# The second selection of a product-key router over 112 candidate sums in place of 256

## The chip, the cores and the metric

The kernel runs on one core of a Trainium2 chip. The metric is the device time of one execution in microseconds (us). In what follows DVE is VectorE, ACT is ScalarE, PE is TensorE, POOL is GpSimd and SP is the engine that only issues transfers here.

## The reference

Two layers work on 512 tokens of width 1024. Each layer has a token mixer (three head groups: sliding-window attention, a state-space model, latent attention) and a product-key expert layer (PEER). Only the expert layer's routing is touched:

```python
q = (hf @ wq).reshape(T, PEER_HEADS, 2, PEER_DKEY // 2)
scores = jnp.einsum('thjd,hjkd->thjk', q, subkeys).astype(jnp.float32)
top_s, top_i = lax.top_k(scores, PEER_TOPK)            # best 16 of 128, for each of the two sides
cand = top_s[:, :, 0, :, None] + top_s[:, :, 1, None, :]   # 16 x 16 sums
best_s, best_c = lax.top_k(cand.reshape(T, PEER_HEADS, PEER_TOPK * PEER_TOPK), PEER_TOPK)
i1 = jnp.take_along_axis(top_i[:, :, 0], best_c // PEER_TOPK, axis=-1)
i2 = jnp.take_along_axis(top_i[:, :, 1], best_c % PEER_TOPK, axis=-1)
experts = i1 * PEER_KEYS + i2
gates = softmax(best_s)
# per token 8 heads x 16 experts: gelu(x . u[expert]) * gate weights the row v[expert], and the rows are summed
```

Both lists of 16 are sorted. A sum of place a of the first list and place b of the second has at least (a+1)(b+1)-1 sums that are no smaller, so only pairs with (a+1)(b+1) <= 16 can be among the best 16.

## The kernel before, in words

The 512 tokens are four tiles of 128 (one token on each partition), and with two layers there are eight tile passes, numbered j or k from 0 to 7. For each pass there are two kinds of work, on every engine interleaved in one program order:

- The **background** of tile j: norm, projections, mixer, output projection, second norm, and `route(j)`. Its weights come in chunks of 1 MB through SP into a buffer of two slots, `WB`.
- The **pairs** of tile k: 128 expert rows of 8 KB for each token (u and v together, so 1 MB for the 128 tokens), fetched by POOL with indirect transfers into a ring of ten buffers. Two rows make one pair, 64 pairs one tile. DVE multiplies each row's u half with `H2` and sums it (L1629), and multiplies by the gate (L1632); ACT computes the gelu weight and a diagonal matrix (L1189 to L1204); PE multiplies the v halves into PSUM (L870), and that frees the two ring buffers for the next gathers.

The interleaving is fixed when the program is built. Each step of the background has a due time counted in pairs (`at(j, step)`, `route_clock(j)`), and after each pair an engine takes the background steps that have come due. Tile j+1's background runs beside tile j's pairs, with a period of 64 pairs. The routing of tile j+1 starts some 10 pairs before tile j's last pair and goes on some 11 pairs into tile j+1's. At the turn DVE also does `sides` (L1636) and `finish` (L1643, L1644) for the tile that has ended, and then the first norm and the state-space steps of tile j+2 (L1361 to L1396).

`route(j)` is on DVE. Each of eight heads has two calls of `top16` on 128 scores, then the sums `CA` (L1600), then `top16` on `CA` (L1603). `top16` is MAX8, FIND_INDEX8 (`max_index`), MATCH_REPLACE8 (`match_replace`), MAX8, FIND_INDEX8; the last two kinds each come with a short MATCH_VALUE_LOAD. Their lines are L1538, L1540 and L1543. After every second head `batch(g)` turns the 32 places found into expert numbers: it splits each place into a row and a column (L1556, L1557, L1559), looks both up by comparing with 0..15, multiplying and summing (L1568, L1571, L1574), and writes `IDX` (L1578), for which POOL's gathers wait. Almost every DVE operation of the routing waits for the one before it by the semaphore `route_step`.

Of the kernel before, what the change touches and what calls it, by code (L numbers as in the profile page):

```python
# [9 lines left out]
ALU = mybir.AluOpType  # L10
# [6 lines left out]
P = 128  # L17
# [23 lines left out]
TOPK = 16  # L41
SLOTS = PH * TOPK
BATCH = 2
BATCHES = PH // BATCH
LOT = SLOTS // BATCHES
PAIRS = SLOTS // 2
# [158 lines left out]
def build(nc, a, out):  # L205
    outer = ExitStack()
    with outer:
# [5 lines left out]
        def place(name, shape, dt=F32, offset=None):  # L213
            nonlocal top
            size = -(-4 * math.prod(shape[1:]) // 32) * 32
            if offset is None:
                offset = top
                top += size
            assert offset + size <= CEILING, (name, offset, size)
            return nc.alloc_sbuf_tensor_at(name, shape, dt, offset=offset)  # L220
# [45 lines left out]
        base = top  # L266
# [28 lines left out]
        B1 = place("B1", [P, PH, TOPK], offset=base + 11264)  # L295
        BC = place("BC", [P, PH, TOPK], U32, offset=base + 11776)
        EQ = place("EQ", [P, LOT, TOPK], offset=base + 12288)
        CA = place("CA", [P, TOPK, TOPK], offset=base + 16384)
        B2 = place("B2", [P, 2, LOT], U32, offset=base + 17408)
        B2f = place("B2f", [P, 2, LOT], offset=base + 17920)  # L300
        EX = place("EX", [P, 2, LOT], offset=base + 18432)
# [921 lines left out]
        def dve_program(dve):  # L1223
# [292 lines left out]
            def route(j):  # L1516
# [5 lines left out]
                def step(ins):  # L1522
                    nonlocal routed
                    routed += 1
                    ins.then_inc(route_step, 1)
# [9 lines left out]
                def top16(values, tops, places):  # L1535
                    for half in range(2):
                        part = slice(8 * half, 8 * half + 8)
                        step(dve.max(tops[:, part], values))  # L1538
                        dve.wait_ge(route_step, routed)
                        step(dve.max_index(places[:, part], tops[:, part], values))  # L1540
                        if half == 0:
                            dve.wait_ge(route_step, routed)
                            step(dve.match_replace(values, tops[:, part], values, LOWEST))  # L1543
                            dve.wait_ge(route_step, routed)

                def batch(g):
                    nonlocal now, batched
                    mine = slice(BATCH * g, BATCH * (g + 1))
                    gate = GATE[:, j % 2, g * LOT:(g + 1) * LOT].rearrange("p (h s) -> p h s", s=TOPK)
                    dve.wait_ge(route_step, routed)  # L1550
                    dve.tensor_tensor(gate, B1[:, mine, :], B1[:, mine, 0:1].to_broadcast([P, BATCH, TOPK]),
                                      ALU.subtract).then_inc(g_in, 1)
                    bc = BC[:, mine, :].rearrange("p h s -> p (h s)")
                    both = slice(2 * BATCH * g, 2 * BATCH * (g + 1))
                    step(dve.tensor_copy(I1f[:, both, :], I1[:, both, :]))
                    step(dve.tensor_scalar(B2[:, 0, :], bc, 4, None, ALU.logical_shift_right))  # L1556
                    step(dve.tensor_scalar(B2[:, 1, :], bc, 15, None, ALU.bitwise_and))  # L1557
                    dve.wait_ge(route_step, routed)
                    step(dve.tensor_copy(B2f[:, :, :], B2[:, :, :]))  # L1559
                    i4 = I1f[:, both, :].rearrange("p (h j) k -> p h j k", j=2)  # L1560
                    eq4 = EQ[:, :, :].rearrange("p (h s) k -> p h s k", h=BATCH)
                    lst = CPK[:, CP_LIST:CP_LIST + TOPK]
                    for i in range(2):
                        now += 0.7
                        yield now
                        next_norm()
                        dve.wait_ge(route_step, routed)
                        step(dve.tensor_tensor(EQ[:, :, :], B2f[:, i, :].unsqueeze(2).to_broadcast([P, LOT, TOPK]),  # L1568
                                               lst.unsqueeze(1).to_broadcast([P, LOT, TOPK]), ALU.is_equal))
                        dve.wait_ge(route_step, routed)  # L1570
                        step(dve.tensor_tensor(eq4, eq4, i4[:, :, i, :].unsqueeze(2).to_broadcast([P, BATCH, TOPK, TOPK]),  # L1571
                                               ALU.mult))
                        dve.wait_ge(route_step, routed)
                        step(dve.tensor_reduce(EX[:, i, :], EQ[:, :, :], AX.X, ALU.add))  # L1574
                    dve.wait_ge(route_step, routed)
                    step(dve.scalar_tensor_tensor(EX[:, 0, :], EX[:, 0, :], float(KEYS), EX[:, 1, :], ALU.mult, ALU.add))
                    dve.wait_ge(route_step, routed)
                    dve.tensor_scalar(IDX[:, j % 2, g * LOT:(g + 1) * LOT], EX[:, 0, :], float(l * EXPERTS), None,  # L1578
                                      ALU.add).then_inc(idx_done, 1)
                    dve.wait_ge(g_exp, BATCHES * j + g + 1)  # L1580
                    step(dve.tensor_reduce(SU[:, :], gate, AX.X, ALU.add))
                    dve.wait_ge(route_step, routed)
                    step(dve.reciprocal(SU[:, :], SU[:, :]))
                    dve.wait_ge(route_step, routed)
                    step(dve.scalar_tensor_tensor(gate, gate, 0.5 / GELU_T,
                                                  SU[:, :].unsqueeze(2).to_broadcast([P, BATCH, TOPK]), ALU.mult, ALU.mult))
                    batched += 1

                for h in range(PH):
                    now = heads[h]  # L1590
                    yield now
                    next_norm()
                    dve.wait_ge(s_ev, PH * j + h + 1)
                    for side in range(2):
                        top16(SC[:, 2 * h + side, :], T1[:, 2 * h + side, :], I1[:, 2 * h + side, :])
                        now += 0.65
                        yield now
                        next_norm()
                    dve.wait_ge(route_step, routed)
                    step(dve.tensor_tensor(CA[:, :, :], T1[:, 2 * h, :].unsqueeze(2).to_broadcast([P, TOPK, TOPK]),  # L1600
                                           T1[:, 2 * h + 1, :].unsqueeze(1).to_broadcast([P, TOPK, TOPK]), ALU.add))
                    dve.wait_ge(route_step, routed)
                    top16(CA[:, :, :].rearrange("p a b -> p (a b)"), B1[:, h, :], BC[:, h, :])  # L1603
                    if h % BATCH == BATCH - 1:
                        now = batches[h // BATCH]
                        yield now
                        next_norm()
                        yield from batch(h // BATCH)
# [144 lines left out]
```

## Time and profile before

| | |
|---|---|
| median of 3 runs | 3413.34 us (3412.1 to 3415.62) |
| the profiled execution's own time | 3416.53 us |
| its span (first to last instruction) | 3414.7 us |
| DVE busy | 2322.2 us, 68% |
| PE busy | 2378.4 us, 70% |
| ACT busy | 1451.5 us, 43% |
| POOL busy | 1145.8 us, 34% |
| data moved | 1336.96 MB, mean 392 GB/s |

The profile is of one execution. Busy time of an engine is a sum over stages in which different things set the pace, so the table says little by itself; the stretches have to be looked at one by one.

### The profile page before, as it was taken

The page shows a single profiled execution, that of the slowest core. Times are in us where ns is not written, and L with a number is a line of the kernel's source. Part 1 is how long each engine was busy: PE and PEld are TensorE (multiplying, and loading weights), DVE is VectorE, ACT ScalarE, POOL GpSimd, SP SyncE. Part 2 cuts the span into 40 slices and gives each one's busy share as a digit, 9 for nine tenths or more (in the row PEclk, how much of TensorE's full clock was granted, in tenths as well). Part 3 has the DMA queues.
Part 4 walks back from the last instruction along what each step waited for, and adds up shares of the span by engine and source line. Part 5 has one row for each costly group of instructions (what it writes and reads, how often), then busy time and mean ns, then how long its engine had stood idle before and what let it go on. Part 6 is the DMA issues. An engine that isn't in the chain of part 4 may idle for free.

```text
span 3414.7 us, 45187 instructions
## 1 busy us (share of the span) xinstructions
PE 2378.4 (70%) x15444; PEld 1167.3 (34%) x15444; DVE 2322.2 (68%) x6119; ACT 1451.5 (43%) x4684; POOL 1145.8 (34%) x1028
## 2 busy tenths in 40 slices
PE   7866877668775767757867577766777577775555
PEld 4552434323441434413334143432434233341111
DVE  4269645796568866787457975579666886579554
ACT  2314543345533455334443345434553345533443
POOL 0013333234433334333333334423343234333442
PEclk9787888778986888878888788987898788886777
DMA  6569999999999999999999999998999999999997
GB/s 245 216 262 390 420 421 420 415 363 420 421 419 391 389 420 388 418 372 408 420 421 419 350 421 421 419 419 345 420 420 420 387 379 420 420 419 370 422 421 331
DMA packets 206171, 1336.96 MB, mean 392 GB/s; under 512 B 24349, under 2 KB 38605, under 8 KB 51318
## 3 DMA queue, kind: packets, MB, share of 16 engines
q0 software_dynamic: 147456, 1073.81, 76.7%
q1 hardware_dynamic: 58486, 260.28, 19.1%
q8 instruction: 122, 2.00, 0.2%
q14 instruction: 107, 0.88, 0.1%
HBM read 1325.59 MB, written 10.70 MB: 391 GB/s over the span
## 4 chain that ended last, share of the span: by engine, by line
DMA 40%; DVE 26%; PE 22%; ACT 5%; issue 4%; POOL 2%; SPq 0%; POOLq 0%; ACTq 0%; DVEq 0%
DMA ringbuf<-in_p_uv,IDX 34%; DVE ringbuf L1629 11%; PE PS L870 9%; DMA WB<-in_p_wi 5%; PE PS L651 4%; POOL ringbuf L534 2%; PE PS L837 2%; PE PS L806 2%; DVE I L1540 2%; ACT v_th L1192 1%; DVE BC L1540 1%; DVE T L1538 1%; ACT DIAG L1204 1%; DVE B L1538 1%; ACT v_w L1197 1%
## 5 line engine op out<-in xcount | busy, mean ns | idle before, releaser
L870 PE MATMUL PS<-ringbuf,DIAG 64*64 64x512 f32 x8192 | 1305.9, 766 | 864.2 <-ACT DIAG L1204 818.2
L534 POOL DMA_INDIRECT ringbuf<-in_p_uv,IDX x1024 | 1145.6, 1119 | 2235.0 <-PE PS L870 1844.7
L1629 DVE SCALAR_TENSOR_TENSOR ringbuf<-ringbuf,H 128x1024 f32<-128x1024 f32 x1024 | 1233.9, 1222 | 739.5 <-DMA ringbuf<-in_p_uv,IDX 736.7
L870 PEld LDWEIGHTS PS<-ringbuf,DIAG 64*64 64x64 f32 x8192 | 314.7, 159 | 1578.6 <-ACT DIAG L1204 1088.6
L1189 ACT ACTIVATE v_sq<-v_y 128x2 f32<-128x2 f32 x512 | 103.9, 203 | 1485.7 <-DVE ringbuf L1629 1485.4
L1197 ACT ACTIVATE v_w<-v_th,v_g 128x1 f32<-128x1 f32 x1024 | 340.7, 380 | 47.9 <-ACT v_th L1192 0.4
L1192 ACT ACTIVATE v_th<-v_sq,v_y 128x1 f32<-128x1 f32 x1024 | 340.4, 379 | 17.2
L1204 ACT ACTIVATE DIAG<-fold,v_w 128x64 f32<-128x64 f32 x1024 | 300.5, 340 | 19.3 <-PE PS L870 2.6
L837 PEld LDWEIGHTS PS<-HT,WB 128*128 128x128 f32 x1856 | 218.7, 197 | 62.6 <-issue 59.2
L837 PE MATMUL PS<-HT,WB 128*128 128x128 f32 x1856 | 229.5, 283 | 0.8 <-DMA WB<-in_p_wq 0.8
L651 PE MATMUL PS<-WB,HT 128*128 128x256 f32 (+2 forms) x816 | 181.0, 378 | 41.3 <-DMA WB<-in_p_wi 41.3
L651 PEld LDWEIGHTS PS<-WB,HT 128*128 128x128 f32 x816 | 148.9, 200 | 102.8 <-DMA WB<-in_p_wi 65.8
L806 PE MATMUL PS<-WB,HT 128*128 128x256 f32 x480 | 114.1, 392 | 22.6 <-DMA WB<-in_p_wo 19.8
L806 PEld LDWEIGHTS PS<-WB,HT 128*128 128x128 f32 x480 | 91.1, 194 | 58.1 <-DMA WB<-in_p_wo 30.3
L1478 DVE CUSTOM_DVE_ANT_0 PB<-PS,BM 128x128 f32<-128x128 f32 (+3 forms) x96 | 47.1, 491 | 90.6 <-PE PS L730 77.0
L1632 DVE TENSOR_TENSOR v_g<-v_y,GATE 128x2 f32<-128x2 f32 x512 | 82.3, 161 | 17.7
L1538 DVE MAX8 T<-SC 128x8 f32<-128x128 f32 x256 | 74.1, 289 | 16.9 <-ACT SC L1143 12.5
L1629 DVE DVE_READ_ACCUMULATOR ringbuf<-ringbuf,H 128x1 f32 x1024 | 84.2, 82 | 0.0
L1540 DVE FIND_INDEX8 I<-T,SC 128x8 uint32<-128x128 f32 x256 | 73.0, 285 | 0.0
L1101 ACT ACTIVATE PB<-PB,NMX 128x128 f32<-128x128 f32 (+3 forms) x96 | 52.9, 551 | 36.5 <-DVE NMX L1478 36.3
L738 PE MATMUL PS<-CPK,PB 128*128 128x128 f32 x240 | 49.9, 308 | 16.1 <-ACT PT L1090 15.0
L1538 DVE MAX8 B<-CA 128x8 f32<-128x256 f32 x128 | 54.8, 428 | 4.4
(276 smaller groups left out, 2216.9 us busy)
## 6 DMA issues: line engine op xcount, KB each, us to landing
WB<-in_p_wq SPq DMA_DIRECT2D x58, 1024.0 KB, 10.4
WB<-in_p_wi SPq DMA_DIRECT2D x37, 1024.0 KB, 11.3
WB<-in_p_ada SPq DMA_DIRECT2D x35, 1024.0 KB, 10.4
WB<-in_p_wo SPq DMA_DIRECT2D x30, 1024.0 KB, 9.5
ringbuf<-in_p_uv,IDX POOLq DMA_INDIRECT x1024, 17.5
WF<-in_p_ada SPq DMA_DIRECT2D x13, 1024.0 KB, 8.1
WB<-in_p_wi SPq DMA_DIRECT2D x14, 768.0 KB, 8.9
SKT<-in_p_sk SPq DMA_DIRECT2D x64, 128.0 KB, 9.5
```

The lines of the kernel that those rows point to most:

```text
L534: pool.indirect_dma_start(out=ring[n % RING], out_offset=None, in_=table, in_offset=bass.IndirectOffsetOnAxis(ap=IDX[:, k % 2, s:s + 1], a ...
L651: last = pe.matmul(PS[:, 4 + i % 2, 0:w], HT[:, k, :], weights(n)[:, k * w:(k + 1) * w], start=(k == 0), stop=(k == KD - 1))
L806: last = pe.matmul(PS[:, 6 + i % 2, 0:WIDE], HT[:, k, :], weights(n)[:, k * WIDE:(k + 1) * WIDE], start=(k == 0), stop=(k == KD - 1))
L837: last = pe.matmul(PS[:, 4 + i % 2, h * P:(h + 1) * P], weights(n)[:, k * WIDE + h * P:k * WIDE + (h + 1) * P], HT[:, k, :], start=(k == 0 ...
L870: mm = pe.matmul(PS[half:half + HALF, 2 * c + r, :], DIAG[r * HALF:(r + 1) * HALF, (n + q) % DIAGS, :], row[r * HALF:(r + 1) * HALF, D + c ...
L1189: act.activation(SQY[:, b, :], Y[:, b, :], ACT.Square, scale=GELU_S / GELU_T).then_inc(squared, 1)
L1192: th = link.mark(act.activation(TH[:, b, q:q + 1], SQY[:, b, q:q + 1], ACT.Tanh, scale=Y[:, b, q:q + 1], bias=Y[:, b, q:q + 1]))
L1197: w = link.mark(act.activation(W[:, b, q:q + 1], TH[:, b, q:q + 1], ACT.Identity, scale=G[:, b, q:q + 1], bias=G[:, b, q:q + 1]))
L1204: act.activation(DIAG[:, n % DIAGS, :], fold[:, :], ACT.Copy, scale=W[:, b, q:q + 1])\
L1538: step(dve.max(tops[:, part], values))
L1540: step(dve.max_index(places[:, part], tops[:, part], values))
L1629: dve.scalar_tensor_tensor(row, row, GELU_T, H2[:, k % 2, :], ALU.mult, ALU.mult, accum_out=Y[:, b, q:q + 1]).then_inc(dotted, 1)
```

## The change

`CA` holds 112 sums in place of 256: rows 0 to 3 of the 16x16 table in full (64 sums), and of rows 4 to 15 only the first four columns (48 sums). It is written by two operations in place of one, and `top16` runs over 112 columns. The place p that is found is turned back in `batch`: the row is max(p >> 4, (p >> 2) - 12), and the column is p - min(16 row, 4 row + 48). This takes one more cast (of the places, into `EX`) and four more operations on 32 columns, each of which waits for the one before.

```diff
+STEEP = 4
+STAIR = STEEP * TOPK + (TOPK - STEEP) * STEEP
...
-        CA = place("CA", [P, TOPK, TOPK], offset=base + 16384)
+        CA = place("CA", [P, STAIR], offset=base + 16384)
...
                     step(dve.tensor_scalar(B2[:, 0, :], bc, 4, None, ALU.logical_shift_right))
-                    step(dve.tensor_scalar(B2[:, 1, :], bc, 15, None, ALU.bitwise_and))
+                    step(dve.tensor_scalar(B2[:, 1, :], bc, 2, None, ALU.logical_shift_right))
+                    step(dve.tensor_copy(EX[:, 0, :], bc))
                     dve.wait_ge(route_step, routed)
                     step(dve.tensor_copy(B2f[:, :, :], B2[:, :, :]))
+                    dve.wait_ge(route_step, routed)
+                    step(dve.scalar_tensor_tensor(B2f[:, 0, :], B2f[:, 1, :], float(3 * STEEP), B2f[:, 0, :],
+                                                  ALU.subtract, ALU.max))
+                    dve.wait_ge(route_step, routed)
+                    step(dve.tensor_scalar(B2f[:, 1, :], B2f[:, 0, :], float(STEEP), float(STEEP * (TOPK - STEEP)),
+                                           ALU.mult, ALU.add))
+                    dve.wait_ge(route_step, routed)
+                    step(dve.scalar_tensor_tensor(B2f[:, 1, :], B2f[:, 0, :], float(TOPK), B2f[:, 1, :], ALU.mult, ALU.min))
+                    dve.wait_ge(route_step, routed)
+                    step(dve.tensor_tensor(B2f[:, 1, :], EX[:, 0, :], B2f[:, 1, :], ALU.subtract))
...
-                    step(dve.tensor_tensor(CA[:, :, :], T1[:, 2 * h, :].unsqueeze(2).to_broadcast([P, TOPK, TOPK]),
-                                           T1[:, 2 * h + 1, :].unsqueeze(1).to_broadcast([P, TOPK, TOPK]), ALU.add))
+                    for r0, r1, width, lo in ((0, STEEP, TOPK, 0), (STEEP, TOPK, STEEP, STEEP * TOPK)):
+                        step(dve.tensor_tensor(
+                            CA[:, lo:lo + (r1 - r0) * width].rearrange("p (a b) -> p a b", b=width),
+                            T1[:, 2 * h, r0:r1].unsqueeze(2).to_broadcast([P, r1 - r0, width]),
+                            T1[:, 2 * h + 1, 0:width].unsqueeze(1).to_broadcast([P, r1 - r0, width]), ALU.add))
                     dve.wait_ge(route_step, routed)
-                    top16(CA[:, :, :].rearrange("p a b -> p (a b)"), B1[:, h, :], BC[:, h, :])
+                    top16(CA[:, :], B1[:, h, :], BC[:, h, :])
```

The due times are not changed, so no step moves against another.

## Rows read from the trace of the kernel before

**Rows 1.** The page: bandwidth in 40 slices of 85.4 us, and the chain by engine.

```profile
GB/s 245 216 262 390 420 421 420 415 363 420 421 419 391 389 420 388 418 372 408 420 421 419 350 421 421 419 419 345 420 420 420 387 379 420 420 419 370 422 421 331
...
DMA 40%; DVE 26%; PE 22%; ACT 5%; issue 4%; POOL 2%; SPq 0%; POOLq 0%; ACTq 0%; DVEq 0%
```

**Rows 2.** Busy time by stretch at one turn between tiles.

```profile
core 0: us, PE busy (x) PEld busy (x) DVE busy (x) ACT busy (x) POOL busy (x), PEclk, DMA share, GB/s
660.00:680.00 20.00, 8.27 (x44) 1.99 (x40) 15.44 (x46) 4.24 (x14) 4.09 (x4) 0.67 1.01 420
680.00:700.00 20.00, 12.49 (x64) 2.61 (x56) 19.25 (x56) 7.51 (x26) 6.58 (x7) 0.62 0.86 319
...
760.00:780.00 20.00, 15.47 (x104) 10.40 (x105) 17.74 (x39) 10.16 (x37) 7.28 (x6) 0.91 1.01 420
```

**Rows 3.** The chain of waits there (start us, us, what).

```profile
663.11 2.67 PE PS L883 x8
...
677.19 0.35 DVE CA L1600
...
723.93 0.35 DVE CA L1600
...
741.54 2.39 DVE ringbuf L1629 x4
...
746.28 3.69 PE PS L870 x16
...
753.67 9.65 DMA WB<-in_p_wi
```

**Rows 4.** DVE in order of time outside the turn and at the start, with idle times.

```profile
1049.88 1.23 DVE L1629 SCALAR_TENSOR_TENSOR ringbuf<-ringbuf,H 128x1024 f32<-128x1024 f32 x1 [2.80 <-DMA ringbuf<-in_p_uv,IDX]
```

**Rows 5.** All engines in order of time, around the first gather.

```profile
218.49 0.18 DVE L1578 TENSOR_SCALAR IDX<-EX 128x32 uint32<-128x32 f32 x1
...
224.41 1.07 POOL L534 DMA_INDIRECT ringbuf<-in_p_uv,IDX  x1 [223.96 <-PE PS L837]
...
235.78 1.22 DVE L1629 SCALAR_TENSOR_TENSOR ringbuf<-ringbuf,H 128x1024 f32<-128x1024 f32 x1 [2.83 <-DMA ringbuf<-in_p_uv,IDX]
```

**Rows 6.** DVE in order of time: one second stage of a head, then one `top16` on 128.

```profile
712.64 0.42 DVE L1600 TENSOR_TENSOR CA<-T 128x256 f32<-128x256 f32 x1
713.09 0.43 DVE L1538 MAX8 B<-CA 128x8 f32<-128x256 f32 x1
...
715.48 0.27 DVE L1538 MAX8 T<-SC 128x8 f32<-128x128 f32 x1
...
719.66 0.29 DVE L1538 MAX8 T<-SC 128x8 f32<-128x128 f32 x1
...
721.38 1.21 DVE L1629 SCALAR_TENSOR_TENSOR ringbuf<-ringbuf,H 128x1024 f32<-128x1024 f32 x1
```

**Rows 7.** DVE in order of time: small operations, two independent ones, then a dependent one.

```profile
108.51 0.27 DVE L1443 TENSOR_TENSOR SQ<-R,CPK 128x112 f32<-128x112 f32 x1
108.69 0.27 DVE L1444 TENSOR_TENSOR SQ<-R,CPK 128x112 f32<-128x112 f32 x1
109.00 0.26 DVE L1445 TENSOR_TENSOR QM<-SQ 128x96 f32<-128x96 f32 x1
```

**Rows 8.** DVE in order of time: the places turned back, and small dependent operations.

```profile
726.92 0.19 DVE L1555 CAST I1f<-I 128x64 f32<-128x64 uint32 x1
727.02 0.17 DVE L1556 TENSOR_SCALAR B<-BC 128x32 uint32<-128x32 uint32 x1
...
313.40 0.19 DVE L1576 SCALAR_TENSOR_TENSOR EX<-EX 128x32 f32<-128x32 f32 x1
313.62 0.18 DVE L1578 TENSOR_SCALAR IDX<-EX 128x32 uint32<-128x32 f32 x1
```

**Rows 9.** Two lines: duration ns min/median/max of all instances.

```profile
L1559 DVE CAST B2f<-B x32: 194/196/421, 213.7 to 3142.0; 128x64 f32<-128x64 uint32 x32
...
L1578 DVE TENSOR_SCALAR IDX<-EX x32: 181/182/423, 218.5 to 3151.6; 128x32 uint32<-128x32 f32 x32
```

## The prediction

> **What bounds the kernel now.** I read the page first, for where the bandwidth is at its ceiling. Most of the 40 slices move 418 to 422 GB/s; there the transfers set the pace and nothing on DVE can matter. Eight places fall short after the start: slice 3 (390, counting from 0), 8 (363), 12 and 13 (391, 389), 17 and 18 (372, 408), 22 (350), 27 (345), 31 and 32 (387, 379) and 36 (370). Slice 15 (388) is another thing, ACT's and DVE's table setup, in the middle of a tile. The first three slices are the prologue and the last one is the tail [rows 1]. The eight come once a tile, at the turn from one tile's pairs to the next.
>
> Next I cut one turn into stretches. DVE is busy 19.25 of 20 us from 680 to 700, while PE is busy 12.49 and the bandwidth has fallen to 319 GB/s; from 760 the bandwidth is back at 420 though DVE still has 17.74 [rows 2]. Then I followed the chain of waits through it. It goes from PE's fold (663.11, L883) to DVE, stays on DVE alone to 743.93, with heads and pairs by turns, and then leaves by ACT and PE (746.28) for the weight loads (753.67) [rows 3]. So at a turn the last wait to end is DVE's own program order: the pairs that would free ring buffers stand behind the routing. A microsecond less on DVE between 663 and 744 is a microsecond less of idle transfer.
>
> That routing work is only half of it. Each turn's chain holds four second stages of heads (the first at 677.19, the last at 723.93, two more between them) [rows 3]. The other four heads come before the turn, where DVE waits for rows: 2.80 us before one L1629 at 1049.88 just after such a head [rows 4]. There a shorter head only makes that wait longer. In the prologue it is the same for another reason: the first indices were written at 218.49, the first gather started at 224.41 because PE's last projection (L837) released it, and DVE waited 2.83 us for the first row at 235.78, with four heads behind it already [rows 5]. Heads 4 to 7 of the first tile come after that, and they fall into the shortfall of slice 3. The other turns have the same order, and so in all eight tiles four heads and two batches (the third and fourth) are on the path.
>
> **The change part by part.** *The selection.* `top16` on 256 columns takes 715.48 - 713.09 = 2.39 us, and on 128 columns 721.38 - 719.66 = 1.72 us [rows 6]. The difference of 0.67 us over five passes and 128 columns is 1.05 ns a column and pass. So 112 columns take 1.72 - 5 x 16 x 1.05 ns = 1.64 us, 0.75 us less than now. The short MATCH_VALUE_LOADs stay.
>
> *The sums.* One operation of 256 columns takes 713.09 - 712.64 = 0.45 us to the start of the next [rows 6]. The new two are independent of each other. Independent operations of 112 columns start 0.18 us apart, and the one that waits for them 0.31 us after the last [rows 7]. At 1.05 ns a column the one of 64 columns takes 0.13 us and the one of 48 columns 0.24 us with its wait, 0.37 together, 0.08 less. Their rows of four columns have no like in the trace; nearest is L1443, in rows of 16. From both sides: 0.26 us if the last one's wait were free as well, and 0.50 if each of the twelve short rows cost 0.01 us extra; I take 0.37. A head saves 0.83 us, between 0.70 and 0.94.
>
> The page "VectorE: DVE Perf Modes" of the Trainium skill (section "The DRAIN you can't avoid") says that an operation starts only when the pipe behind the one before is empty, and so to count operations and not semaphores. The trace agrees for dependent operations and differs for independent ones, which overlap here: 0.18 us apart at a duration of 0.27 [rows 7]. Going by that rule the two sums would save nothing, a head 0.75 us, and the cast would cost its full 0.19 us, a batch 1.09; the whole change would be worth 8 x (3.00 - 2.18) = 6.6 us.
>
> *Turning places back.* The extra cast stands in a run of independent ones that start 0.10 us apart (726.92, 727.02) [rows 8]: 0.10 us. The four new operations each wait for the one before. Two such of 32 columns start 0.22 us apart (313.40, 313.62) [rows 8]: 0.88 us. Together 0.98 us a batch. A cast and a TENSOR_SCALAR of this size sometimes take 0.42 us in place of 0.19 (median 196 and 182 ns, maximum 421 and 423) [rows 9]; two of the five new ones are of these kinds. I add 0.02 for them and take 1.00. Bounds: 0.90, if the four start 0.20 us apart (their 0.18 to 0.19 us and hardly a wait), and 1.42 if both stall each time. Nothing on other engines hides this: where the chain is DVE's, each of the five is on it. Behind them stands the next pair, and behind that the ring buffers. The numbers for POOL's gathers still come earlier than now, since each batch has two shorter heads in front of it (2 x 0.83 against 1.00).
>
> *The sum.* At each turn 4 x 0.83 - 2 x 1.00 = 1.32 us, and at eight turns 10.6 us. This is less than each shortfall, so it is not cut off: the smallest, slice 3, lacks (420 - 390) / 420 x 85.4 = 6.1 us [rows 1]. What is saved at the turn comes out whole, since behind 744 the chain runs through PE and weight loads at full bandwidth, and the same bytes start earlier. Before the turns DVE saves as much, 4 x 0.83 - 2 x 1.00 each time, and it is worth nothing: the wait for the row at 1049.88 would only be longer [rows 4].
>
> The profiled execution took 3416.53 us with a span of 3414.7; with 10.6 less it would take 3405.9. The median of the runs is 3413.34, 3.2 below that execution, so I predict 3402.7 us, 0.31% faster.
>
> **The rivals.**
> *Everything counts.* If the four heads before a turn also brought something (DVE enters the turn with less behind it), the whole DVE saving counts: 64 x 0.83 - 32 x 1.00 = 21.1 us, 3392.2. Against it stands the wait of 2.80 us ahead of the turn [rows 4] and the fold of PE, which DVE has to wait for at 663.11 [rows 3]. 8%.
> *It comes back later.* The transfers are the limit of most of the kernel, and after each turn the chain lies on weight loads of 9.65 us [rows 3]. If these are timed by something other than DVE's release, the 1.32 us is waited for there, and the time stays at 3413. For it: DMA is 40% of the chain [rows 1]. Against it: the chain reaches the load by DVE, ACT and PE without a gap. 18%.
> *The unary operations stall.* The new cast and TENSOR_SCALAR take 0.42 us each time, so a batch costs 1.42 us and a turn saves 3.32 - 2.84 = 0.48 us: 3.8 us in all, 3409.5. For it: the maxima of [rows 9]; against it the medians there. 7%. The page "SBUF — State Buffer" of the Trainium skill names a port pair that DVE shares with GpSimd and that copies, casts and TENSOR_SCALARs lock; it fits these maxima, and by it the gathers' descriptors can wait as well.
> *The new chain costs more than the heads save.* The change turns slower when a batch costs more than 2 x 0.83 = 1.66 us. If all five operations cost the stalled 0.42 us and a wait of 0.03, a batch costs 2.25 us, a turn loses 4.50 - 3.32 = 1.18 us and the kernel 9.4 us: 3422.8. Only the two unary kinds show such durations; the dependent pair at 313.40 doesn't [rows 8]. 5%.
> That the change doesn't do what it says is not likely: 112 columns are fewer than 256, and MAX8 is priced by columns.
>
> **How the numbers follow.** The forecast has 62%; its own range comes from the bounds: a turn saves between 4 x 0.70 - 2 x 1.42, about 0, and 4 x 0.94 - 2 x 0.90 = 1.96 us, so between 0 and 15.7 us; both ends at once are unlikely, and 5 to 15 us, 3398 to 3408, is where most of it lies. To hold 8 in 10 the range must take in the case of 3409.5 and part of that of 3413, so 3395 to 3412. What a measurement of this kernel can tell from no change is about 0.2%, 6.8 us. Faster by more than that: most of the forecast's own range (0.60) and the case in which everything counts (0.08), 0.68. Within it: 0.26. Slower: 0.06.
>
> **What would show it.** In the profile after: MAX8, FIND_INDEX8 and MATCH_REPLACE8 on `CA` at about 278, 269 and 259 ns; 112 columns from the first MAX8 to the next operation in 1.64 us; the two sums in 0.37; the run from the cast of `B2f` to L1568's successor 0.88 us longer; the bandwidth of the eight places higher by 1.5% of a slice (some 6 GB/s), and the slices between unchanged; DVE's waits for rows before the turns longer. Wrong would be: new operations more than 0.22 us apart, or the turns shortened but the weight loads behind them not starting earlier, or DVE gaps appearing within a turn.

## The result, and the profile after

| | before | after |
|---|---|---|
| median (8 runs each) | 3414.11 us (3411.41 to 3419.05) | 3404.32 us (3398.03 to 3409.66) |
| ratio after / before | | 0.9975, 95% interval 0.9965 to 0.9986 |
| profiled execution, span | 3414.7 us | 3402.4 us |
| DVE busy | 2322.2 us | 2296.8 us |

By the ratio the change is worth 8.5 us (4.8 to 11.9); 10.6 were forecast, 0.31%. It is small but clear of noise.

The page of the kernel after, its line of DVE, its bandwidth in 40 slices (now of 85.1 us) and the chain by engine:

```profile
PE 2396.6 (70%) x15444; PEld 1175.1 (35%) x15444; DVE 2296.8 (68%) x6343; ACT 1449.8 (43%) x4684; POOL 1140.3 (34%) x1028
...
GB/s 236 221 255 394 420 421 420 419 360 420 421 419 394 392 420 392 419 386 411 420 421 418 362 420 421 420 419 359 420 421 419 386 386 421 420 419 379 422 421 327
...
DMA 43%; DVE 24%; PE 22%; ACT 5%; issue 4%; POOL 2%; SPq 0%; POOLq 0%; ACTq 0%; DVEq 0%
```

The slices at the ceiling stay where they were. Of the eight places seven are higher (350 to 362, 345 to 359, 370 to 379, 372 and 408 to 386 and 411) and slice 8 is not (363 to 360) [rows 1]. DVE has given up 2% of the chain and transfers have taken 3%.

The turn of [rows 2] in stretches of the kernel after:

```profile
core 0: us, PE busy (x) PEld busy (x) DVE busy (x) ACT busy (x) POOL busy (x), PEclk, DMA share, GB/s
660.00:680.00 20.00, 8.60 (x40) 2.08 (x40) 15.08 (x44) 4.07 (x13) 4.10 (x4) 0.67 1.01 419
680.00:700.00 20.00, 12.61 (x64) 2.91 (x64) 19.07 (x64) 7.57 (x27) 6.64 (x7) 0.67 0.86 328
...
720.00:740.00 20.00, 13.64 (x132) 7.00 (x128) 19.02 (x58) 8.64 (x29) 9.13 (x9) 0.96 0.91 342
740.00:760.00 20.00, 13.25 (x72) 7.47 (x76) 19.52 (x39) 6.63 (x22) 5.27 (x6) 0.74 0.98 396
760.00:780.00 20.00, 14.81 (x114) 9.31 (x107) 18.29 (x39) 10.23 (x37) 6.88 (x6) 0.99 1.01 422
```

It is still a stretch in which DVE is full and the transfers are not. The chain of waits through it, which answers to [rows 3], has the same stations:

```profile
664.50 3.06 PE PS L885 x8
...
742.01 2.39 DVE ringbuf L1645 x4
...
746.75 3.69 PE PS L872 x16
...
754.98 9.21 DMA WB<-in_p_wi
```

From the fold's start to DVE's last pair of the block it was 741.54 - 663.11 = 78.43 us and is 742.01 - 664.50 = 77.51, although the fold took 0.39 us more (3.06 for 2.67): 1.31 us less for DVE, and 1.32 had been forecast. From there to the weight load it was 12.13 us and is 12.97; what PE does in between took longer in this execution, so of the single turn's gain little is to be seen at 754.98. Over more turns it shows: from the start of DVE's closing product (L1643 before, L1659 after) to SP's next load of `in_p_wi` behind the turn, the turns of tiles 1 to 6 took 528.9 us together before and 523.4 now, 522.2 in a second profile of the same kernel. That is 5.5 and 6.7 us less, where 6 x 1.32 = 7.9 were forecast: most of what the turns save reaches the weight loads. I call a turn the time from the start of the closing product (L1643 before, L1659 after; in the first tile, which has none, the start of the third row's L1629) to the end of the fourth batch's last gate operation. DVE in order of time at the two ends of tile 1's turn, before and after:

```profile
665.80 1.23 DVE L1643 TENSOR_TENSOR PS<-PS,MOD 128x1024 f32<-128x1024 f32 x1 [3.81 <-PE PS L883]
...
737.34 0.19 DVE L1585 SCALAR_TENSOR_TENSOR GATE<-GATE,SU 128x32 f32<-128x32 f32 x1
```


```profile
667.58 1.23 DVE L1659 TENSOR_TENSOR PS<-PS,MOD 128x1024 f32<-128x1024 f32 x1 [4.19 <-PE PS L885]
...
737.74 0.19 DVE L1598 SCALAR_TENSOR_TENSOR GATE<-GATE,SU 128x32 f32<-128x32 f32 x1
```

That is 737.93 - 667.58 = 70.35 us now, and it was 737.53 - 665.80 = 71.73. The eight turns were 572.3 us together and are 561.5, 10.8 less, of 10.6 forecast.

How the parts were priced can be read off one head and one batch. DVE in order of time, after:

```profile
724.00 0.34 DVE L1614 TENSOR_TENSOR CA<-T 128x64 f32<-128x64 f32 x2
724.37 0.28 DVE L1540 MAX8 B<-CA 128x8 f32<-128x112 f32 x1
...
726.42 0.17 DVE L1559 TENSOR_SCALAR B<-BC 128x32 uint32<-128x32 uint32 x1
726.50 0.17 DVE L1560 CAST EX<-BC 128x32 f32<-128x32 uint32 x1
726.71 0.20 DVE L1562 CAST B2f<-B 128x64 f32<-128x64 uint32 x1
726.94 0.19 DVE L1564 SCALAR_TENSOR_TENSOR B2f<-B2f 128x32 f32<-128x32 f32 x1
727.17 0.18 DVE L1567 TENSOR_SCALAR B2f<-B2f 128x32 f32<-128x32 f32 x1
727.38 0.19 DVE L1570 SCALAR_TENSOR_TENSOR B2f<-B2f 128x32 f32<-128x32 f32 x1
727.61 0.19 DVE L1572 TENSOR_TENSOR B2f<-EX,B2f 128x32 f32<-128x32 f32 x1
727.72 1.22 DVE L1645 SCALAR_TENSOR_TENSOR ringbuf<-ringbuf,H 128x1024 f32<-128x1024 f32 x1
```

The two sums take 724.37 - 724.00 = 0.37 us (0.37 forecast). The five new operations: the cast to `EX` 0.08, and from the cast to `B2f` at 726.71 to the next pair at 727.72 it takes 1.01 us. Before, it took 0.10 from that cast to the next pair:

```profile
727.32 0.41 DVE L1559 CAST B2f<-B 128x64 f32<-128x64 uint32 x1
727.42 1.22 DVE L1629 SCALAR_TENSOR_TENSOR ringbuf<-ringbuf,H 128x1024 f32<-128x1024 f32 x1
```

That is 0.08 + 1.01 - 0.10 = 0.99 us together (1.00 forecast). And the groups by shape, after (busy us, mean ns):

```profile
L1540 DVE MAX8 B<-CA 128x8 f32<-128x112 f32 x128 | 35.5, 278 | 4.4
L1542 DVE FIND_INDEX8 BC<-B,CA 128x8 uint32<-128x112 f32 x128 | 34.3, 268 | 0.0
L1545 DVE MATCH_REPLACE8 CA<-B,CA 128x112 f32<-128x112 f32 x64 | 16.5, 258 | 0.0
L1614 DVE TENSOR_TENSOR CA<-T 128x64 f32<-128x64 f32 x64 | 14.1, 220 | 0.9
L1614 DVE TENSOR_TENSOR CA<-T 128x48 f32<-128x48 f32 x64 | 12.9, 201 | 0.0
```

278, 269 and 259 ns had been forecast. The rows of four columns cost nothing extra: at 1.05 ns a column the 48 columns are 50 of the 201 ns, which leaves 151, and the 64 columns in rows of 16 are 67 of 220, which leaves 153.

Last, how far a single profile carries. The row of L1629 (L1645 after) over all its instances gives the start of the first and of the last pair row; before, then after:

```profile
L1629 DVE SCALAR_TENSOR_TENSOR ringbuf<-ringbuf,H x1024: 1204/1224/1300, 235.8 to 3397.7; 128x1024 f32<-128x1024 f32 x171
```

```profile
L1645 DVE SCALAR_TENSOR_TENSOR ringbuf<-ringbuf,H x1024: 1204/1224/1298, 237.8 to 3384.5; 128x1024 f32<-128x1024 f32 x171
```

From first to last it was 3161.9 us and is 3146.7, 15.2 less. Two of these microseconds are lost again in a longer prologue, in which the change had only the first tile's first heads. Over the profiles of this study the first row started anywhere from 229.3 us (the change in its late half) to 248.5 (the last kernel below). The sum of the turns repeats best (561.5 and 562.0 us in two profiles of the change), the median of the runs is what counts, and the span of one execution is the worst of the three.

### The profile page after: what moved, and what is told of

Its sections match the earlier page's. It is cut to its first block, busy times and chain, and to the rows that moved or that the text cites. A ratio compares the mean times of both kernels' runs of the same rounds, so it can differ in the third digit from the quotient of the medians.

```text
span 3402.4 us, 45411 instructions
## 1 busy us (share of the span) xinstructions
PE 2396.6 (70%) x15444; PEld 1175.1 (35%) x15444; DVE 2296.8 (68%) x6343; ACT 1449.8 (43%) x4684; POOL 1140.3 (34%) x1028
## 4 chain that ended last, share of the span: by engine, by line
DMA 43%; DVE 24%; PE 22%; ACT 5%; issue 4%; POOL 2%; SPq 0%; POOLq 0%; ACTq 0%; DVEq 0%
DMA ringbuf<-in_p_uv,IDX 36%; DVE ringbuf L1645 10%; PE PS L872 9%; DMA WB<-in_p_wi 5%; PE PS L653 4%; PE PS L808 2%; POOL ringbuf L536 2%; PE PS L839 2%; DVE I L1542 1%; ACT v_th L1194 1%; ACT DIAG L1206 1%; DVE EQ L1584 1%; DVE T L1540 1%; DVE EX L1587 1%; DVE EQ L1581 1%
## 5 line engine op out<-in xcount | busy, mean ns | idle before, releaser
L1645 DVE SCALAR_TENSOR_TENSOR ringbuf<-ringbuf,H 128x1024 f32<-128x1024 f32 x1024 | 1234.8, 1222 | 739.5 <-DMA ringbuf<-in_p_uv,IDX 736.3
L1540 DVE MAX8 T<-SC 128x8 f32<-128x128 f32 x256 | 73.9, 289 | 17.0 <-ACT SC L1145 12.6
L1645 DVE DVE_READ_ACCUMULATOR ringbuf<-ringbuf,H 128x1 f32 x1024 | 84.0, 82 | 0.0
L1092 ACT ACTIVATE PT<-PS 128x128 f32<-128x128 f32 (+3 forms) x96 | 40.3, 420 | 38.7 <-PE PS L740 38.6
## 6 DMA issues: line engine op xcount, KB each, us to landing
WB<-in_p_ada SPq DMA_DIRECT2D x35, 1024.0 KB, 10.8
ringbuf<-in_p_uv,IDX POOLq DMA_INDIRECT x1024, 17.4
```

The lines of the kernel that those rows point to most:

```text
L1645: dve.scalar_tensor_tensor(row, row, GELU_T, H2[:, k % 2, :], ALU.mult, ALU.mult, accum_out=Y[:, b, q:q + 1]).then_inc(dotted, 1)
```

## The experiments

Each was run against the kernel before on the same chip. "Turns" is the sum of the eight turns against the 572.3 us before; "first to last" is the time between the first and the last pair row against 3161.9.

| kernel | ratio to before (95%) | us by the ratio | turns | first to last |
|---|---|---|---|---|
| the change | 0.9975 (0.9965 to 0.9986) | -8.5 | -10.8 | -15.2 |
| the change again | 0.9972 (0.9960 to 0.9984) | -9.6 | -10.3 | -14.7 |
| short selection alone | 0.9920 (0.9907 to 0.9934) | -27.4 | -26.4 | -24.2 |
| turning back alone | 1.0032 (1.0020 to 1.0044) | +10.9 | +16.9 | +16.2 |
| turning back alone, again | 1.0040 (1.0027 to 1.0054) | +13.7 | +17.4 | +17.6 |
| late half alone | 0.9958 (0.9944 to 0.9971) | -14.4 | -10.7 | -11.4 |
| late half alone, again | 0.9956 (0.9942 to 0.9969) | -15.0 | -10.5 | -5.9 |
| early half alone | 1.0004 (0.9995 to 1.0013) | +1.4 | +0.3 | -1.3 |
| three operations hidden | 0.9953 (0.9940 to 0.9966) | -16.1 | -15.8 | -18.0 |
| closer due times | 0.9985 (0.9976 to 0.9994) | -5.1 | other content | -3.9 |
| hidden, closer due times | 0.9968 (0.9956 to 0.9979) | -10.9 | other content | -13.4 |
| hidden, lead 61 | 0.9929 (0.9915 to 0.9943) | -24.3 | other content | -25.5 |
| hidden, closer, lead 61 | 0.9941 (0.9926 to 0.9957) | -20.2 | other content | -24.1 |

**The short selection alone.** The 112 sums, with the places read as if there were 256. It leaves out the turning back, so its results are wrong and it fetches other rows.

```diff
-                    step(dve.tensor_scalar(B2[:, 1, :], bc, 2, None, ALU.logical_shift_right))
-                    step(dve.tensor_copy(EX[:, 0, :], bc))
+                    step(dve.tensor_scalar(B2[:, 1, :], bc, 15, None, ALU.bitwise_and))
...
-                    step(dve.scalar_tensor_tensor(B2f[:, 0, :], B2f[:, 1, :], float(3 * STEEP), B2f[:, 0, :],
-                                                  ALU.subtract, ALU.max))
...
```

> This kernel has the 112 sums and the short selection, but reads the places as if there were 256 (row = p >> 4, column = p & 15), so it leaves out the turning back and fetches other experts. My theory, that only DVE work at the eight turns counts and counts in full: a turn is 4 x 0.83 = 3.32 us shorter, the kernel 26.6 us faster than before (about 3387.5), and DVE's stretch from the last tile's closing product to the fourth batch's end falls from 72.0 to about 68.7 us. The rival that everything counts: 64 x 0.83 = 53 us faster. The rival that it comes back at the weight loads: no more than 5 us faster, with the stretch just as much shorter.

27.4 us faster (22.6 to 31.8), of 26.6. DVE's busy time fell from 2322.2 to 2271.1 us, 51 us, so half of the saving is gone without a trace, as it should be if only four heads of eight count. DVE in order of time, the two ends of tile 1's turn in this kernel:

```profile
662.76 1.23 DVE L1648 TENSOR_TENSOR PS<-PS,MOD 128x1024 f32<-128x1024 f32 x1 [3.53 <-PE PS L885]
...
731.02 0.19 DVE L1587 SCALAR_TENSOR_TENSOR GATE<-GATE,SU 128x32 f32<-128x32 f32 x1
```

68.45 us, 3.3 less than before for 4 x 0.83. Both rivals ("everything counts", 53 us; "it comes back later", 5 us at most) are out.

**The turning back alone.** The kernel before, with the five operations added on a scratch buffer `B3`.

```diff
+                    step(dve.tensor_copy(B3[:, 0, :], bc))
                     dve.wait_ge(route_step, routed)
                     step(dve.tensor_copy(B2f[:, :, :], B2[:, :, :]))
+                    dve.wait_ge(route_step, routed)
+                    step(dve.scalar_tensor_tensor(B3[:, 1, :], B2f[:, 1, :], float(3 * STEEP), B2f[:, 0, :],
+                                                  ALU.subtract, ALU.max))
...
```

> The kernel before with the 256 sums, plus the cast and the four dependent operations of the turning back, on a buffer that nothing reads. My theory: 2 x 1.00 us more at each turn, 16 us slower than before (about 3430), a turn's DVE stretch of 74.0 us. The rival that everything counts: 32 us slower. The rival that the two unary operations stall each time: 23 us slower. The rival that turns are made up for later: within 3 us of before.

> The same kernel as e2_turning_only, which measured 10.9 us slower where 16 were expected while its eight turns were 16.9 us longer together. If the difference is the spread of the prologue (the first pair began between 229 and 241 us in the profiles so far), this run comes out nearer to 16 (13 to 19) slower; if a part of a turn's loss is made up later, it stays at 11.

10.9 us slower (6.8 to 15.0), and 13.7 (9.2 to 18.5) in the second run. The turns were 16.9 and 17.4 us longer, 1.06 us a batch, and so were the stretches from first to last row. The rivals of 32 us and 23 us are out, and that of 3 us. Whether 2 to 5 us of a loss are made up somewhere stays open: the second interval holds 16, the first one doesn't quite.

**Late half and early half.** The change for heads 4 to 7 and the third and fourth batch alone, or for the others alone. Late:

```diff
-        CA = place("CA", [P, STAIR], offset=base + 16384)
+        CA = place("CA", [P, TOPK * TOPK], offset=base + 16384)
...
+                    if g >= BATCHES // 2:
+                        step(dve.tensor_scalar(B2[:, 1, :], bc, 2, None, ALU.logical_shift_right))
+                        step(dve.tensor_copy(EX[:, 0, :], bc))
...
+                    else:
+                        step(dve.tensor_scalar(B2[:, 1, :], bc, 15, None, ALU.bitwise_and))
...
+                    if h >= PH // 2:
...
+                        top16(CA[:, 0:STAIR], B1[:, h, :], BC[:, h, :])
+                    else:
...
+                        top16(CA[:, :], B1[:, h, :], BC[:, h, :])
```

> The change made in heads 4 to 7 and the third and fourth batch alone; heads 0 to 3 and the first two batches are as before. My theory: all of the change's gain, 10 us faster than before. The rival that everything counts: half of it, about 5 us. If the gain comes from somewhere else altogether, less still.

> The change made in heads 0 to 3 and the first two batches alone; the later ones are as before. My theory: nothing, within 3 us of before, while DVE's busy time falls by half of what the whole change takes off (some 12 us). The rival that everything counts: 5 us or more faster.

> The change in heads 4 to 7 and the last two batches alone, as in e3_late_heads. Expected the same as the whole change, 10 us faster than before (8 to 13); 14 again would mean that the early half of the change costs something.

The early half changes nothing: ratio 1.0004, turns +0.3 us. That the change is really in there is seen in the groups of this kernel by shape, half of the instructions with 112 columns and half with 256:

```profile
L1540 DVE MAX8 B<-CA 128x8 f32<-128x256 f32 x64 | 27.4, 428 | 2.2
...
L1540 DVE MAX8 B<-CA 128x8 f32<-128x112 f32 x64 | 17.8, 278 | 2.2
```

Its DVE is busy 2311.3 us, 10.9 less than before, for nothing. The late half gives all: 14.4 us (9.9 to 19.1) and 15.0 (10.6 to 19.8), with turns 10.7 and 10.5 us shorter. This is the main test of the prediction's step from 21 us of saved DVE time to 10.6 of saved kernel time, and it holds.

Where the early half's time goes can be seen in the trace. DVE's wait for rows in the stretch ahead of tile 1's turn, from the first MAX8 of the routing (L1538, L1540 in the half) to the closing product; first the kernel before (584.64 to 665.80), then the early half alone (586.79 to 668.37):

```profile
DVE ringbuf L1629 <- DMA ringbuf<-in_p_uv,IDX: 14.1, 8, 3.6
```

```profile
DVE ringbuf L1656 <- DMA ringbuf<-in_p_uv,IDX: 16.1, 10, 3.3
```

Over the seven such stretches of a kernel (the first tile has none) the wait is 100.8 us before. It is 110.5 with the early half (9.7 more, and 7 x 1.32 = 9.2 of work is gone), 108.3 and 110.6 with the whole change, 100.4 and 100.6 with the late half, 122.7 with the short selection alone (21.9 more, for 23.2 of work), and 86.9 in both profiles with the turning back alone (13.9 less, for 14.0 of added work). In all these profiles the seven stretches together stay between 566.0 and 568.4 us long. So what DVE saves or spends there is made up by its wait for rows.

By what was expected of the repeat, 14 us again would mean that the early half costs something, since the whole change gave only 8.5 and 9.6. The other evidence is against a cost: the early half alone costs nothing, the turns are as short with the early half as without (10.8 and 10.3 against 10.7 and 10.5), and the medians are alike (3404.3 and 3405.2 us for the whole, 3403.5 and 3405.8 for the late half; the kernels before beside them had 3414.1, 3415.3, 3419.3 and 3417.6). The whole and the late half weren't run on one chip, and their intervals overlap. In these profiles the late half's turns are 10.7 us shorter and its time 14.4 to 15.0, so part of its lead over the whole is not in the turns. A few microseconds either way stay open.

**The change again.**

> The change itself once more, on the same chip as the three that follow. Expected by my theory 10.6 us faster than before. The change in its late half alone measured 14.4 us faster: if the early half cost something (decode operations ahead of the turn), this run stays at 8 or 9 us while the stretches of the turns are as short as there; if the two differ by the prologue alone, the time from the first pair to the last is within 3 us of that run's.

9.6 us faster (5.5 to 13.7). From first to last row 3147.2 us, against 3150.5 for the late half alone: within 3.3.

**Three of the four operations hidden.** The operations that only the column needs go behind the 512-column operations of the row's lookup.

```diff
                     step(dve.scalar_tensor_tensor(B2f[:, 0, :], B2f[:, 1, :], float(3 * STEEP), B2f[:, 0, :],
                                                   ALU.subtract, ALU.max))
...
                         step(dve.tensor_tensor(EQ[:, :, :], B2f[:, i, :].unsqueeze(2).to_broadcast([P, LOT, TOPK]),
                                                lst.unsqueeze(1).to_broadcast([P, LOT, TOPK]), ALU.is_equal))
+                        if i == 0:
+                            step(dve.tensor_scalar(B2f[:, 1, :], B2f[:, 0, :], float(STEEP), float(STEEP * (TOPK - STEEP)),
+                                                   ALU.mult, ALU.add))
...
+                        if i == 0:
+                            step(dve.scalar_tensor_tensor(B2f[:, 1, :], B2f[:, 0, :], float(TOPK), B2f[:, 1, :],
+                                                          ALU.mult, ALU.min))
...
+                        if i == 0:
+                            step(dve.tensor_tensor(B2f[:, 1, :], EX[:, 1, :], B2f[:, 1, :], ALU.subtract))
```

> The change, with three of the four new dependent operations put between the lookups of the row (one behind each of the 512-column operations, where they only have to be done before the lookup of the column). My theory: each costs 0.10 us there instead of 0.22, a batch 0.62 instead of 1.00, a turn 0.76 us less than the change's, the kernel 16.7 us faster than before and 6 us faster than the change. The rival that operations are what costs, with or without a wait: no difference from the change.

16.1 us faster than before (11.6 to 20.5), 16.7 expected; on the same chip the change itself gave 9.6 (5.5 to 13.7). The two intervals overlap, but the turns agree: they are 5.5 us shorter than in the change (556.5 against 562.0), and 6 were expected. DVE in order of time in this kernel, the row's lookup of a fourth batch:

```profile
728.85 0.73 DVE L1574 TENSOR_TENSOR EQ<-B2f,CPK 128x512 f32<-128x512 f32 x1
729.50 0.30 DVE L1577 TENSOR_SCALAR B2f<-B2f 128x32 f32<-128x32 f32 x1
729.83 0.69 DVE L1580 TENSOR_TENSOR EQ<-EQ,I1f 128x512 f32<-128x512 f32 x1
730.44 0.19 DVE L1583 SCALAR_TENSOR_TENSOR B2f<-B2f 128x32 f32<-128x32 f32 x1
730.66 0.69 DVE L1586 TENSOR_REDUCE EX<-EQ 128x32 f32<-128x512 f32 x1
```

From L1580 to L1586 are 0.83 us. In the change the two large ones stand 0.73 us apart (64 places, median), as before, so the operation between costs 0.10 and not the 0.22 that it costs in a chain. At L1577 one of the occasional stalls shows (0.30 in place of 0.18). The operations and their work are the same as in the change: what is saved is only the waiting of each for the one before.

**Closer due times.** The same operations as the change, the routing packed closer so that about 11 us of it come ahead of each turn.

```diff
-        now += 2.0
+        now += 1.5
...
-                        now += 0.65
+                        now += 0.5
```

> The change, with the due times of the routing closer together (1.5 steps a head instead of 2.0, 0.5 a side instead of 0.65): the same operations, but both lookups of the second batch, head 4 and the first side of head 5 come before the turn, where DVE waits for rows. My theory, that DVE time before the turn is free and at the turn counts in full: some 11 us of work leave each turn; the shortfall of a turn is about 12 us, so it shrinks by 5 to 9 us, since DVE is then nearly full before the turn and part of the lag is only moved; the kernel 50 us faster than before, between 30 and 75. The rival that a turn's work counts wherever it stands: no more than the change's 10 us.

This expectation failed: 5.1 us faster than before (2.0 to 8.2), less than the change alone. The turns did become 20 us shorter each, 50.4 in place of 70.4, part of it pairs that now fall outside them, but it bought nothing. What was given back is in the waits of DVE in this kernel (us in total, times, longest):

```profile
DVE ringbuf L1645 <- DMA ringbuf<-in_p_uv,IDX: 751.6, 521, 3.7
DVE ZB L1363 <- PE PS L638: 38.5, 8, 11.2
DVE PS L1659 <- PE PS L885: 13.4, 8, 2.1
```

The kernel before waited for that PE result once, in the first tile:

```profile
DVE ZB L1361 <- PE PS L636: 11.8, 1, 11.8
```

Now it waits at every tile, some 4 us each. DVE reaches the state-space steps before PE has projected the next tile's input, since norm, transposes and projection of the next tile come at their old due times. In order of time:

```profile
1126.67 0.69 DVE L1363 TENSOR_TENSOR ZB<-PS,CS 128x512 f32<-128x512 f32 x1 [4.57 <-PE PS L638]
```

While DVE stands there in its program order, the pairs behind it stand too. That is 27 us more than before (38.5 - 11.8). But the wait for the fold became 14 us shorter (13.4, and 27.8 before), so the two together explain some 12 us of the 45 that are missing from the 50 expected. The rest may be lag that was only moved ahead of the turn, as the expectation allowed; no run here separates it.

**Closer due times and hidden operations.**

> The hidden operations and the closer due times together. My theory: as e7_sooner, and 3 to 6 us faster than it, unless the turns' shortfall is used up there; in that case the same.

10.9 us faster than before (7.2 to 15.0), 5.8 more than the closer due times alone, as on top of the change: the hidden operations keep their worth.

**The whole background three pairs earlier.** The next tile's norm and projection move along with the routing here.

```diff
-LEAD = 58
+LEAD = 61
```

> The hidden operations, and the whole background three pairs earlier against the pairs (the lead 61 in place of 58), so that three pairs' worth of routing, some 9 us of it on DVE, comes before each turn and the first norm and state-space steps move with it: no new wait of DVE for PE at L1363. If DVE work before a turn is free: 20 us or more faster than e6_hidden. If what counts is all of DVE's work from the routing's start to the state-space products, wherever the turn lies in it, then within 5 us of e6_hidden (16 us faster than before).

> The same lead of 61 with the closer due times. The wait at L1363 that e7_sooner brought was 38.5 us in all; the first norm starts three pairs earlier here, but so does what waits for it, so the wait stays; expected within 5 us of e8_both, faster only if work before the turn is free after all.

With the hidden operations 24.3 us faster than before (19.5 to 29.0), median 3395.43: the best of all complete kernels here, and faster than both the kernel before and the change. It falls between the two cases that were set up: 3.7 us below the hidden operations by the medians and 8 us by the ratios (on another chip, with intervals that just overlap), not 20, although the turns are 155 us shorter in all. The new wait at L1363 didn't come, and DVE's wait for the fold nearly went (27.8 us in the kernel before). Another one came instead: the copy of the ended tile's result (`sides`, L1653) now waits for PE at every tile. DVE's waits in this kernel:

```profile
DVE ZB L1363 <- PE PS L638: 11.7, 1, 11.7
DVE PS L1660 <- PE PS L885: 4.2, 5, 2.1
DVE SIDES L1653 <- PE PS L872: 16.2, 8, 5.9
```

In the kernel with the hidden operations alone the waits for the fold were 23.9 us and those at L1653 were 5.2, so 20 us of the one are gone and 11 us of the other have come: 9 us less together, and 4 to 8 us came out. That the second wait took back the first one's gain fits these sums, but no run separates it. With the closer due times as well it is 20.2 us (14.7 to 25.3); the wait at L1363 stays there (36.9 us), as expected, but the time is 9 us better than without the lead by the ratios, and 4.2 by the medians, where less than 5 was expected. The two ran on different chips, so whether that expectation failed is open. A gain there wouldn't be the wait at L1363; a smaller loss at the fold (14.5 us without the lead, 8.5 with it) is the candidate, not shown by itself.

## Why the prediction was right

It was right in its result: 3402.7 us forecast and 3404.32 measured, 0.31% and 0.25%, inside 3395 to 3412. By its steps:

- *Eight turns bound by DVE, everything else by transfers.* Shown by the two halves: the same edit is worth 14 to 15 us in heads 4 to 7 and nothing in heads 0 to 3. The prologue's share was nothing too; the early half has the first tile's first heads in it.
- *A microsecond of DVE at a turn is a microsecond of the kernel.* Held for work that is taken away (26.4 us of turns, 27.4 of time). For work that is added the turns grew by 16.9 and 17.4 us and the time by 10.9 and 13.7; the first interval (6.8 to 15.0) doesn't reach 16.9, though the rows from first to last took 16.2 and 17.6 us more, so whether a part is made up stays open.
- *DVE work before a turn is worth nothing.* Held for the change's own 1.32 us a turn, and for the 3.3 saved and 2 added by its two parts: the wait for rows ahead of the turns took up what was saved, as forecast (7.5 and 9.8 us longer in seven stretches, of 9.2). It doesn't hold for moving work there. In the kernels with closer due times or the longer lead some 9 to 11 us more of DVE work stand ahead of each turn (the estimates of their expectations), some 70 to 90 us in all, and beside the same kernel without the move they gave between 5 us of loss and 9 of gain. The prediction doesn't need this, since the change moves no step.
- *A head saves 0.83 us.* 3.30 us a turn for four heads in the kernel with the short selection alone (26.4 / 8), 0.82 a head.
- *A batch costs 1.00 us.* 0.99 in the timeline above, 1.06 to 1.09 by the turns of the kernels with the operations added to the old selection. The stall of the unary operations, the rival of 1.42 us, is rare: of the cast's 32 instances five and of the TENSOR_SCALAR's two took over 230 ns. These two, after:

```profile
L1567 DVE TENSOR_SCALAR B2f<-B2f x32: 180/180/237, 214.7 to 3129.3; 128x32 f32<-128x32 f32 x32
...
L1560 DVE CAST EX<-BC x32: 168/172/321, 214.0 to 3128.7; 128x32 f32<-128x32 uint32 x32
```

- *1.32 us a turn, 10.6 in all.* 10.8 and 10.3 in the two profiles of the change. The time moved by 8.5 and 9.6.
- *A longer wait for rows ahead of the turns.* It came, as said above. The total over the kernel doesn't show it: DVE idled 1092.5 us before (3414.7 - 2322.2) and 1105.6 after (3402.4 - 2296.8), 13 more, but its waits for rows are 736.7 and 736.3 us. That total moves by itself, though: it was 711.9 and 729.1 in two profiles of the late half.
- *The weight loads behind a turn start earlier*, or else the gain comes back later. They do, by 5.5 and 6.7 us over six turns, of 7.9; the two parts of the change move them as they move the turns (18.7 us earlier with the short selection alone, 14.4 later with the turning back alone). That the transfers run at full bandwidth right behind 744 was read too favourably: 740 to 760 moved 374 GB/s before, and the ceiling comes from 760 on.
- *Bandwidth of the eight places up by 6 GB/s.* On the whole (by 3 to 14 in seven of them), with slice 8 down by 3. The 11 slices of the eight places fell short of 420 GB/s by 476 GB/s in sum before, by 411 and 409 in the two profiles of the change, 487 in the early half and 539 and 547 in the turning back alone. In windows of 20 us at that turn 740 to 760 rose from 374 to 396 GB/s, and 720 to 740 fell from 367 to 342: against such fixed borders the dip itself moves by more than it shrinks.

The rival of 6.6 us came from the rule in the Trainium skill, page "VectorE: DVE Perf Modes", section "The DRAIN you can't avoid", that an operation starts only when the pipe is empty. The same section adds that a next operation that isn't held starts earlier, which the rival left out. The trace agrees with the addition: the two independent sums took 0.37 us together, and a small operation behind a large independent one 0.10. The times alone couldn't have excluded 6.6 us (4.8 to 11.9, and 5.5 to 13.7); the starts of the operations and the turns (10.8 and 10.3) do.

In the profile of the kernel after, 17 of the 224 casts and TENSOR_SCALARs of 32 and 64 columns (L1557 to L1567, L1591) took over 230 ns, up to 409, with medians of 172 to 195. All 17 lie beside one of POOL's gather instructions, though only 68 of the 224 do. The Trainium skill's page "SBUF — State Buffer" (section "Who interferes with whom") names a port pair which DVE's casts and TENSOR_SCALARs can lock against GpSimd. The trace agrees with that, and shows the stalls as too rare to matter here.

## What to carry to other kernels

Where a kernel is bound by transfers in most of its time, find the places where the bandwidth falls short, follow the chain of waits through one of them, and count only the instructions of the edit that lie on it; here half of the saved DVE time was worth its full length and half was worth nothing. Small operations that depend on each other cost two times what independent ones do (0.22 and 0.10 us at 32 columns), so put them behind large operations that don't need them: here this gave some 6 us of the 16. Moving work out of a full stretch was worth far less here than shrinking it. In each of the four kernels that moved it DVE met a new wait for PE further on in its program order (L1363 or L1653), which explains a part of the loss; the rest is open.

## What the runs showed of the hardware that was not expected

The prologue, in which this kernel moves some 50 MB (235 us at 225 GB/s) before the first expert row can be used, doesn't repeat well. Two profiles of one kernel, the late half, had the first row at 229.3 and 236.8 us, and over all kernels with the due times of before it lay between 229.3 and 238.1 us. That spread of 9 us is as large as the whole effect of the change, and it sits in the first 7% of the time. In the kernels with closer due times or the longer lead, whose prologue is ordered differently, it lay between 239.3 and 248.5.
